# Products of ones by ones on TensorE at eight places of a diffusion backbone step

### What is the reference?

```python
def trunk_layer(x, mod, s0_ret, s0_hg, use_rope, lp):
    sh1, sc1, g1, sh2, sc2, g2, sh3, sc3, g3 = jnp.split(mod, N_MOD, axis=-1)
    nw = lp['norm_w']
    x = x + 0.5 * g1 * swiglu(modulate(rms_norm(x, nw[0]), sh1, sc1), lp['ffn1_w13'], lp['ffn1_w2'])
    mix, s_ret, s_hg = mixer(modulate(rms_norm(x, nw[1]), sh2, sc2), s0_ret, s0_hg, use_rope, lp)
    x = x + g2 * mix
    x = x + 0.5 * g3 * swiglu(modulate(rms_norm(x, nw[2]), sh3, sc3), lp['ffn2_w13'], lp['ffn2_w2'])
    return x, s_ret, s_hg

def mixer(h, s0_ret, s0_hg, use_rope, lp):
    proj = h @ lp['w_in']          # D_MODEL 1024 -> eleven projections
    ...                            # retention of 4 heads, HGRN2 of 8 heads, both directions
    merged = jax.nn.sigmoid(gr) * y_ret + jax.nn.sigmoid(gh) * y_hg
    out = merged @ lp['w_o']
    ...
```

### What does the change do?

Products of ones at eight places.

A new helper multiplies `ones` by itself, `count` times, into the first 128 columns of a bank which a later matmul with start=True overwrites. It is called ahead of the first and of the last pair of the first norm, ahead of the first slabs, of the second half of the second norm, of the first hf0 slab, of unit 1 and of the output of the second HGRN2 half, and of the transposes ahead of up2. In hg_unit and hg_out the wait for the bank moves ahead of the other waits, and for the first slab it moves ahead of the wait for the split.

```diff
--- before.py
+++ after.py
@@ -411,17 +411,25 @@
             instruction.then_inc(mix_free[MIX_BANK[name]], 1)
 
 
+        def idle_products_pe(pe, bank, count):
+
+            for _ in range(count):
+                pe.matmul(bank[:, 0:P], ones[:], ones[:], start=True, stop=True)
+
         def first_slabs_pe(pe):
 
             shift_pe(pe, 0)
             shift_pe(pe, 1)
+            acc_begin(pe, ORDER[0])
+            idle_products_pe(pe, acc_of(ORDER[0]), 8)
             for step in range(KT):
                 pe.wait_ge(hlo_done, step + 1)
                 for n in range(min(step + 1, FIRST)):
                     key_ = ORDER[n]
                     if n == step:
                         wait_split(pe, n)
-                        acc_begin(pe, key_)
+                        if n:
+                            acc_begin(pe, key_)
                     for k in range(0 if n == step else step, step + 1):
                         for m, (w, r) in enumerate(((w_hi, h_hi), (w_hi, h_lo), (w_lo, h_hi))):
                             done = pe.matmul(acc_of(key_), w[:, n, k * P:(k + 1) * P], r[:, k, :],
@@ -436,6 +444,8 @@
             n, near = N[key_], key_[0] in ("hf0", "hf1") and key_[1] % 2 == 0
             wait_split(pe, n)
             acc_begin(pe, key_)
+            if key_ == ("hf0", 0):
+                idle_products_pe(pe, acc_of(key_), 22)
             for at, k in enumerate(k_of):
                 if tiles:
                     pe.wait_ge(tiles[0], tiles[1] + at + 1)
@@ -672,7 +682,10 @@
         def norm_first_pe(pe):
 
             bank = mix_begin(pe, "norm0")
+            idle_products_pe(pe, acc[0], 16)
             for pair in range(KT // 2):
+                if pair == KT // 2 - 1:
+                    idle_products_pe(pe, acc[0], 8)
                 pe.wait_ge(sq_pair, pair + 1)
                 done = pe.matmul(bank[:, 0:T], ones[:], sil[:, pair % 2, :], start=(pair == 0), stop=(pair == KT // 2 - 1))
                 done.then_inc(mix_done if pair == KT // 2 - 1 else sq_used, 1)
@@ -680,6 +693,8 @@
         def norm_second_pe(pe, half):
             cols = slice(half * T_HALF, (half + 1) * T_HALF)
             bank = mix_begin(pe, f"norm{1 + half}")
+            if half:
+                idle_products_pe(pe, bank, 8)
             pe.wait_ge(sq_added, HALVED - 1 + (KT - 1 - HALVED) * (1 + half))
             pe.matmul(bank[:, cols], ones[:], sq_sum[:, cols], start=True, stop=False)
             pe.wait_ge(sq_done, KT // 2 + HALVED + (KT - HALVED) * (1 + half))
@@ -996,13 +1011,15 @@
                 dve.tensor_tensor(q_lev[:, v % 2, :], q_lev[:, v % 2, :], q_half(f), ALU.mult).then_inc(hg_qk, 1)
 
         def hg_unit_pe(pe, f, v):
+            bank = mix_begin(pe, f"hu{f}{v}")
+            if (f, v) == (1, 1):
+                idle_products_pe(pe, bank, 36)
             if v == 0:
                 pe.wait_ge(hg_ksum, f + 1)
                 mix_read(pe, "qT")
             else:
                 pe.wait_ge(hg_qk, LEVELS * f + v)
             ks, qs = (k_sum[:], q_half(f)) if v == 0 else (k_lev[:, (v - 1) % 2, :], q_lev[:, (v - 1) % 2, :])
-            bank = mix_begin(pe, f"hu{f}{v}")
             for hh in range(HALF_HEADS):
                 cols = slice(hh * P, (hh + 1) * P)
                 done = pe.matmul(bank[:, cols], ks[:, cols], qs[:, cols], start=True, stop=True)
@@ -1038,13 +1055,15 @@
                                        mix[MIX_BANK[name]][:, :, 0:OUT], ACT.Copy), name)
 
         def hg_out_pe(pe, f):
+            bank = mix_begin(pe, f"ho{f}")
+            if f:
+                idle_products_pe(pe, bank, 16)
             mix_read(pe, f"hu{f}{LEVELS}")
             for pair in range(2):
                 mix_read(pe, f"hx{f}{pair}")
             pe.wait_ge(hg_s0, f + 1)
             for c in range(NT):
                 acc_read(pe, ("hi", 1, c))
-            bank = mix_begin(pe, f"ho{f}")
             for hh in range(HALF_HEADS):
                 cols, vals = slice(hh * P, (hh + 1) * P), slice((HALF_HEADS * f + hh) * P, (HALF_HEADS * f + hh + 1) * P)
                 pe.matmul(bank[:, cols], att[:, cols], v_hg[:, 0, vals], start=True, stop=False)
@@ -1561,6 +1580,8 @@
                     pe.wait_ge(merged, 2)
                     turn_pe(pe, "mT1", tiles_of(sig_gh)[KT // 2:])
             ret_state_pe(pe, 1)
+            acc_begin(pe, ("up2", 0))
+            idle_products_pe(pe, acc_of(("up2", 0)), 22)
             for b in range(2):
                 pe.wait_ge(h3_done, 2 * b + 2)
                 turn_pe(pe, f"h3T{b}", tiles_of(flat_b)[b * KT // 2:(b + 1) * KT // 2])
```

### What does the profiler show before the change?

How to read it: one execution, slowest core, us unless ns; L and a number is a source line. 1 busy time by engine, 2 the same in 40 slices (tenths; PEclk the granted TensorE clock), 3 DMA queues, 4 the chain that set the end, 5 groups by cost and what they waited for, 6 DMA issues and landing times.

```text
span 917.3 us, 10598 instructions; the slowest of 8 cores (911.3 to 917.3 us)
## 1 busy us (share of the span) xinstructions
PE 848.3 (92%) x4009; PEld 704.8 (77%) x4009; DVE 622.1 (68%) x911; ACT 343.5 (37%) x471; POOL 83.5 (9%) x78
## 2 busy tenths in 40 slices
PE   4899999999999999996898999977989998979995
PEld 2788888888888888894886889866878886668884
DVE  3849766756566655468587555768649828979995
ACT  3231111001110001125645554455636447567882
POOL 0214221111211111220000000000000000000000
PEclk9599999999999999999899999997989999989999
DMA  8869855555555563231743344454426389979990
GB/s 247 256 189 321 277 184 184 185 182 193 207 199 181 186 234 108 95 112 46 260 145 107 100 139 177 161 160 140 138 76 217 115 263 343 292 262 323 339 309 23
DMA packets 49635, 176.04 MB, mean 192 GB/s; under 512 B 6288, under 2 KB 6576, under 8 KB 49456
## 3 DMA queue, kind: packets, MB, share of 16 engines
q1 hardware_dynamic: 48144, 170.77, 55.9%
q10 hardware_dynamic: 1440, 4.59, 1.3%
HBM read 172.70 MB, written 2.64 MB: 191 GB/s over the span
## 4 chain that ended last, share of the span: by engine, by line
PE 81%; DVE 10%; ACT 4%; issue 3%; DMA 2%; SPq 0%; POOL 0%; DVEq 0%; ACTq 0%; POOLq 0%
PE acc L443 45%; PE acc L475 8%; PE acc L491 8%; PE mix L1426 3%; PE acc L427 3%; DVE w_lo L371 3%; PE mix L475 3%; PE mix L565 1%; PE mix L1008 1%; ACT w_hi L359 1%; DMA c_col<-c_col_dram 1%; PE mix L499 1%; PE acc L456 1%; DMA raw<-w_dram 1%; PE mix L1024 1%
## 5 line engine op out<-in xcount | busy, mean ns | idle before, releaser
L371 DVE TENSOR_TENSOR w_lo<-raw,w_hi 128x1024 fp32r<-128x1024 f32 x183 | 221.3, 1224 | 90.6 <-ACT w_hi L359 57.9
L443 PE MATMUL acc<-h_hi,w_hi 128*128 128x512 f32 (+1 forms) x480 | 182.0, 379 | 6.4 <-DVE w_lo L371 6.4
L443 PE MATMUL acc<-h_lo,w_hi 128*128 128x512 f32 (+1 forms) x480 | 181.4, 378 | 0.0
L443 PE MATMUL acc<-h_hi,w_lo 128*128 128x512 f32 (+1 forms) x480 | 181.1, 377 | 0.0
L359 ACT ACTIVATE w_hi<-raw 128x1024 fp32r<-128x1024 f32 x109 | 113.4, 1054 | 33.4 <-DMA raw<-w_dram 14.0
L349 POOL TENSOR_SCALAR w_hi<-raw 128x1024 fp32r<-128x1024 f32 x74 | 83.3, 1126 | 329.7 <-PE acc L443 245.9
L443 PEld LDWEIGHTS acc<-h_hi,w_hi 128*128 128x128 f32 x480 | 91.7, 191 | 23.2 <-DVE w_lo L371 6.8
L443 PEld LDWEIGHTS acc<-h_lo,w_hi 128*128 128x128 f32 x480 | 91.6, 191 | 16.4
L443 PEld LDWEIGHTS acc<-h_hi,w_lo 128*128 128x128 f32 x480 | 91.5, 191 | 16.4
L535 DVE CUSTOM_DVE_ANT_0 dump<-ada_raw,c_row 128x1024 f32<-128x1024 f32 x64 | 93.8, 1466 | 0.5 <-DMA ada_raw<-ada_dram 0.5
L371 DVE TENSOR_TENSOR w_lo<-raw_late,w_hi 128x1024 fp32r<-128x1024 f32 x55 | 66.3, 1223 | 12.2 <-ACT w_hi L359 11.9
(11 more groups left out here) (311 smaller groups left out, 1319.0 us busy)
## 6 DMA issues: line engine op xcount, KB each, us to landing
raw<-w_dram SPq DMA_DIRECT2D x183, 512.0 KB, 5.3
ada_raw<-ada_dram SPq DMA_DIRECT2D x72, 512.0 KB, 4.7
raw_late<-w_dram SPq DMA_DIRECT2D x55, 512.0 KB, 9.4
x<-x_dram SPq DMA_DIRECT2D x4, 512.0 KB, 9.8
mod_rows<-mod_rows_dram SPq DMA_DIRECT2D x4, 512.0 KB, 6.1
hg_sin<-s_hg_dram SPq DMA_DIRECT2D x2, 512.0 KB, 5.7
out_hg_dram<-hg_attout ACTq DMA_DIRECT2D x2, 512.0 KB, 2.7
ret_sin<-s_ret_dram ACTq DMA_DIRECT2D x1, 1024.0 KB, 10.7
```

What stands on the lines that cost most here:

```text
L371: dve.tensor_tensor(w_lo[:, n % SLOTS, :], raw_of(n), w_hi[:, n % SLOTS, :].bitcast(F32), ALU.subtract).then_inc(lo_split, 1)
L443: done = pe.matmul(acc_of(key_)[:, 0:2 * P] if near else acc_of(key_), w[:, n % SLOTS, at * P:(at + 1) * P], r[:, k, :].rearrange("p (c t) ...
```

### How fast was the old version?

| what | value |
|---|---|
| time, median of 3 runs | 918.74 us (918.02 to 919.26) |
| the profiled execution's own time | 919.13 us |
| its span, slowest core (core 0); all cores | 917.3 us; 911.3 to 917.3 us |
| TensorE matmuls busy | 848.3 us, 92% of the span |
| VectorE, ScalarE, GpSimd busy | 622.1, 343.5, 83.5 us |
| mean granted clock of TensorE, core 0; all cores | 0.961; 0.955 to 0.974 |
| chain that ended last | TensorE 81%, VectorE 10%, ScalarE 4%, issue 3%, DMA 2% |
| TensorE's longest wait at L1008 (hg_unit), L1050 (hg_out), L499 (transposes) | 11.5, 5.0, 4.9 us |
| its wait at L443 (wide slab), L684 (second norm), L427 (first slabs) | 6.4, 3.3, 3.2 us |

### Did it help?

The edit cost 0.65% of the run time.

The changed kernel takes 924.74 us (median of 6 runs, 923.53 to 925.10) where the kernel before takes 919.0 us: slower, ratio 1.0065, 95% interval 1.0054 to 1.0076. The profiled execution took 924.98 us; its slowest core is core 5 with 923.2 us, the eight cores span 914.4 to 923.2 us. Before, the slowest was core 0. In the later runs, those of the experiments, cores 0 and 1 ran several us slower than the others in many executions, so each median given for them is of the executions without that, and the slowest of cores 2 to 7 (mean over executions) stands beside it.

A forecast was written before the change was run, and what follows sets the result against it. The prediction took TensorE to bound most of the span. It added 8.8 us for three insertions behind waits and took off 6.5 us for three inside waits: 918.7 + 8.8 - 6.5 = 921.0 us, range 914.5 to 925.0.

The forecast's parts named there:

- Which insertions stand behind their wait: Three insertions, in the first norm, the last norm and at hf0, stand behind the wait that ended last: together 8.8 us lost.
- hf0, forecast at a loss of 5 us: At hf0, 22 products behind the wait for w_lo take 7 us; the slab behind them saves 2.
- First norm, forecast at 1.8 us: At the first norm's last pair, which follows the third without a pause, eight products add 1.8 us.
- Second norm, forecast at 2.0 us: In the last norm, eight products after the wait for x_own's bank add 1.8 us, likely 2.0 with the clock falling.
- Unit 1, forecast at a gain of 1.5 us: 36 products inside an 11.5 us wait save about 1.5 us; the gap behind them may still let the clock fall.
- Output of HGRN2 and up2, forecast at 2.5 us each: Products inside waits of 5.0 and 4.9 us spare later half-clock work, saving 2.5 us at each place.
- No gain at the first slabs: Eight products ahead of the first slab are too short to raise the clock reliably; no gain in the slowest core.
- strongest way to the other side: The eight products ahead of the first slab raise the clock near 31 us, saving about 6 us and giving 915 us.
- The direction: Whole kernel: slower 0.44, within 0.2% 0.26, faster by over 0.2% 0.30.

### Why was the prediction right in direction and too small?

**The main cause.** The kernel became slower because three of the eight insertions, those ahead of the first norm's last pair, in the second norm and at hf0, stand behind the wait that ended last, so that their products run while the data of the next real matmul are already there. Without these three the kernel takes 912.1 us instead of 924.7; with them alone the slowest of cores 2 to 7 takes 928.7 us instead of 916.4. Moving one line, the wait for w_lo at hf0 from ahead of the 22 products to behind them, brings 924.7 to 917.2 us with every product still executed; between the second norm and the second hf0 slab alone the mean core gains 6.6 us by it. So at hf0 it is the place and not the products. In the two norms the wait was not moved; there the products' cost is shown by taking them away.

**Which insertions stand behind their wait: right, for all three.** The prediction read this from the releaser in the rows of TensorE and from the order of the program. After the change TensorE waits as long ahead of the products (3.33 us for x_own in the second norm, 6.49 us for w_lo at hf0) as it did before, and for the same releaser; in the first norm the last pair still follows without a pause.

**hf0, forecast at a loss of 5 us: right.** Measured from the second norm on, the first hf0 slab came 6.6 us later, and the slab gave 1.8 us back at the full clock: 4.8 us. Without the 22 products the loss is gone at that point of the program.

**First norm, forecast at 1.8 us: mis-sized.** The eight products were priced at the full clock. On core 5 they took 3.3 us, from 17.40 to 20.74, since TensorE ran at half clock there; the last pair then took 1.02 instead of 2.08 us, and 2.25 us were left as the mean of the cores. The granted clock of the trace before stood at 1.00 there, and the duration of a pass is what should have been read: 3.53 us for four passes is 0.88 us each, and 0.51 us each at the full clock (1.02 us for two). The Trainium skill, TensorE: Matmul & The Clock Gate, Part 1: The HAM clock gate, says that the clock's records in a trace can be unreliable and should be cross-checked. This trace agrees that a check is due: 1.00 stands beside passes of 0.88 us.

There is a second cost of the first norm's eight. On five of the eight cores of the changed kernel they left the clock high, the eight products ahead of the first slabs took 2.0 to 2.7 instead of 3.76 us, 2.9 to 4.0 us of the wait were left behind them, and the clock fell again before the slabs. With the first norm's eight alone taken away the kernel takes 920.2 us, 4.5 us less; what is beyond the 2.25 us varies between executions, and its size is not settled.

**Second norm, forecast at 2.0 us: mis-sized.** It measured 3.1 us, by the same step: TensorE had waited 3.3 us, and eight products took 3.2 us on core 5, mostly at half clock, and not 1.8 to 2.0. This step was not taken away by itself: it is 3.1 us in the change, 3.2 us in the kernel with only the three insertions behind a wait, and 0.2 us without them.

**Unit 1, forecast at a gain of 1.5 us: mis-sized.** It gained 0.3 us, and 0.3 to 1.4 us in the other kernels with 36 products there. The prediction named the gap between the end of the products and the end of the wait, but hoped that the clock would mostly last. The 36 end 2.3 to 3.4 us before the wait does, and on six of eight cores the unit did not run at the full clock throughout (1.19 to 1.73 us instead of 0.91). With 46 products and at most 1.2 us of gap it ran at the full clock on all eight, and the half gained 2.1 us up to its output.

**Output of HGRN2 and up2, forecast at 2.5 us each: right.** Measured 2.6 us each, the gaps being 1.5 us and less. In the kernel with only the three insertions behind a wait, which lacks these two, neither gain appears (0.2 us each on cores 2 to 7).

**No gain at the first slabs: right for the changed kernel, for a reason that the prediction had only in part.** It held the eight products ahead of the first slab for too short, and 0.9 to 4.0 us of the wait were indeed left behind them on every core; 13 of the first slabs' 96 matmuls ran at half rate, in the mean of the cores, and 16 before. What it did not see is the part that the first norm's eight have in this: in the kernel with only the five insertions inside waits at most 0.2 us is left on seven of eight cores, and 4 of the 96 run at half rate. The prediction's strongest way to the other side was that the eight raise the clock near 31 us; this appeared there (at 31.2 us on core 5), and with the first norm's eight alone taken away on three of eight cores. The 1.2 us that the changed kernel gains between the first norm's end and the first wide slab are not shown to be theirs: the kernel with only the three insertions behind a wait gains 1.2 us there too.

**The sum.** Forecast: 8.8 us of loss and 6.5 us of gain, 921.0 us. By the points of the program: losses 2.25, 3.1 and 4.8 us, gains 1.2 us at the first slabs, 0.3, 2.6 and 2.6 us later, and 1.2 us of delay between hf0 and unit 0 that no insertion stands in; the mean core ends 4.65 us later. The slowest core ends 5.9 us later. Which core is the slowest changes from execution to execution (core 5, 7, 1, 0, 0 and 4 in the six), and the moment at which the clock returns at the start differs from core to core: 7.8 to 16.8 us after the first slab's first matmul. The Trainium skill, TensorE: Matmul & The Clock Gate, Part 1: The HAM clock gate, says that this ramp varies from run to run of one kernel. The cores here agree, with these 7.8 to 16.8 us. The direction, to which the prediction gave a chance of 0.44, came out of the right mechanism; that 924.74 us still lies 0.3 us inside the upper end of the range is partly luck. Not settled: the 1.2 us between hf0 and unit 0, and how much of the slowest core's surplus is chance.

### What carries over to other kernels?

Work that only keeps TensorE's clock up belongs ahead of the wait it is to fill, in program order and for every semaphore that can end last: look at the releaser in brackets, find its wait in the code, and put the products in front of that line. Size them to the end of the wait and not less. Behind products at the full clock, gaps of up to 1.6 us left the clock up here, while gaps of 2.3 to 3.4 us slowed unit 1 on most cores, the shorter of them as well as the longer. Where TensorE came to the products at half clock, at the start, a gap of 0.8 us was already too much, and one of 0.5 us was not. Price them at the clock that TensorE has when it reaches them, read from the duration of a neighbouring matmul of known size.

### What did the runs show of the hardware that was not expected?

The profile can show a granted clock of 1.00 while the matmuls run at half rate. In the kernel before, this window of core 0 (stretch, length; busy PE, PEld, DVE, ACT, POOL; granted clock; DMA) lies over most of the four passes of the first norm, which run from 16.15 to 19.68 us:

```profile
16.00:19.00 3.00, 2.85 (x4) 1.13 (x4) 2.48 (x5) 0.04 (x1) 0.00 (x0) 1.00 0.99 341
```

It says 1.00, and the passes take 0.88 us each; two passes of the same shape took 1.02 us together on core 5 of the changed kernel once the clock was up, and 2.08 us at 0.50. The first clock event of core 0 in this trace lies at 19.3 us, in the last of the passes: the 1.00 ahead of it stands for the lack of an event.

Raising the clock early can cost more than not raising it. Eight products that took 3.76 us at half clock bridged the wait ahead of the first slabs on 18 of 24 cores, in the three kernels that have none in the first norm. With the clock raised by eight earlier products the same eight took 2.03 us on four cores of the changed kernel; 3.3 to 4.0 us of the wait were left, and the clock fell in them.
